# Gates and the short convolution's factor of the last 128 tokens move into the head-pair iterations

**Profiler page.** The page is one execution under the profiler, slowest core; times in us unless marked ns, Lnnn a source line. Parts: engine busy times, 40 slices in busy tenths (PEclk is TensorE's granted clock), DMA queues, the critical chain, the costliest instruction groups (busy, mean ns, idle before and its releaser), DMA issues.

```text
span 621.8 us, 8764 instructions; the slowest of 8 cores (616.0 to 621.8 us)
## 1 busy us (share of the span) xinstructions
PE 590.4 (95%) x3378; PEld 504.9 (81%) x3378; DVE 503.1 (81%) x793; ACT 344.9 (55%) x433; POOL 33.9 (5%) x61
## 2 busy tenths in 40 slices
PE   4899999999999999999999999998778999999996
PEld 2899989889989889889888887876557977888884
DVE  3763996986995985958949999989979768999995
ACT  5654743425443425235425248767676667877784
POOL 2320200100000100100101000000000000000000
PEclk9899999999999999999999999999889999999999
DMA  8911542613722613404215139999999989999950
GB/s 252 298 43 62 180 136 69 202 37 102 238 69 68 198 42 101 138 34 170 70 58 183 66 134 313 312 286 311 304 334 303 328 283 294 323 336 334 320 189 34
DMA packets 33420, 117.42 MB, mean 189 GB/s; under 512 B 4625, under 2 KB 4785, under 8 KB 33362
## 3 DMA queue, kind: packets, MB, share of 16 engines
q1 hardware_dynamic: 31104, 112.74, 56.1%
q0 software_dynamic: 2128, 3.96, 2.6%
q10 hardware_dynamic: 146, 0.16, 0.1%
HBM read 116.16 MB, written 0.66 MB: 188 GB/s over the span
## 4 chain that ended last, share of the span: by engine, by line
PE 73%; DMA 13%; DVE 10%; ACT 3%; issue 1%; SPq 0%; DVEq 0%
PE ps L356 28%; PE ps L389 17%; PE ps L373 10%; DMA raw_early<-wt 9%; PE ps L370 6%; PE ps L448 5%; DMA w_raw<-wt 4%; PE ps L667 3%; DVE w_lo L334 3%; PE ps L652 2%; DVE u_acc L1245 1%; DVE u_odd L1245 1%; ACT w_hi L329 1%; PE ps L572 1%; PE ps L654 1%
## 5 line engine op out<-in xcount | busy, mean ns | idle before, releaser
L329 ACT ACTIVATE w_hi<-w_raw 128x1024 fp32r<-128x1024 f32 x115 | 120.7, 1057 | 43.6 <-PE ps L373 23.1
L334 DVE TENSOR_TENSOR w_lo<-w_raw,w_hi 128x1024 fp32r<-128x1024 f32 x112 | 135.0, 1218 | 9.3 <-ACT w_hi L329 8.8
L356 PE MATMUL ps<-h_a,w_hi 128*128 128x512 f32 (+1 forms) x304 | 89.6, 380 | 2.4 <-DVE h_a L458 2.4
L373 PE MATMUL ps<-h_b,w_hi 128*128 128x256 f32 (+2 forms) x384 | 91.7, 317 | 0.0
L356 PE MATMUL ps<-h_b,w_hi 128*128 128x512 f32 (+1 forms) x304 | 86.9, 371 | 0.0
L356 PEld LDWEIGHTS ps<-h_a,w_hi 128*128 128x128 f32 x304 | 54.9, 193 | 12.6 <-DVE h_a L458 2.9
L370 PE MATMUL ps<-h_b,w_lo 128*128 128x128 f32 (+2 forms) x384 | 65.1, 251 | 0.0
L356 PEld LDWEIGHTS ps<-h_b,w_hi 128*128 128x128 f32 x304 | 54.8, 188 | 11.0
L370 PEld LDWEIGHTS ps<-h_b,w_lo 128*128 128x128 f32 x384 | 60.9, 188 | 0.0
L373 PEld LDWEIGHTS ps<-h_b,w_hi 128*128 128x128 f32 x384 | 58.8, 192 | 0.0
L389 PE MATMUL ps<-w_hi,n_t 128*128 128x512 f32 x176 | 57.7, 399 | 0.0
(11 more groups left out here) (223 smaller groups left out, 1120.2 us busy)
## 6 DMA issues: line engine op xcount, KB each, us to landing
w_raw<-wt SPq DMA_DIRECT2D x115, 512.0 KB, 4.7
raw_mid<-wt SPq DMA_DIRECT2D x35, 512.0 KB, 15.7
raw_more<-wt SPq DMA_DIRECT2D x28, 512.0 KB, 15.7
raw_early<-wt SPq DMA_DIRECT2D x12, 512.0 KB, 21.8
xin<-x SPq DMA_DIRECT2D x8, 512.0 KB, 12.4
raw_late<-wt SPq DMA_DIRECT2D x7, 512.0 KB, 9.4
raw_last<-wt SPq DMA_DIRECT2D x6, 512.0 KB, 9.9
row<-rows POOLq DMA_DIRECT2D x5, 512.0 KB, 10.1
```

The source lines that it names most:

```text
L329: act.activation(weights(n)[HI], raw(n), ACT.Copy).then_inc(w_hi_done, 1)
L334: eng.tensor_tensor(lo, raw(n), hi.bitcast(F32), ALU.subtract).then_inc(w_lo_p if by_pool(n) else w_lo_v, 1)
L356: last = pe.matmul(o, w[a][:, kd * P:(kd + 1) * P], moving(i, kd, b), start=(kd == 0 and a == b), stop=(kd == KD - 1 and a == LO))
L373: last = pe.matmul(both, w[HI][:, block], moving(kd), start=(kd == 0), stop=(kd == KD - 1))
```

**Starting point.**

| what | value |
|---|---|
| median of 3 runs | 624.75 us |
| profiled execution, its own time | 623.59 us |
| its span on the slowest core, core 2 | 621.8 us |
| TensorE busy | 590.4 us (95%) |
| VectorE busy | 503.1 us (81%) |
| ScalarE busy | 344.9 us (55%) |
| read from DRAM | 116.16 MB, 188 GB/s over the span |
| chain of waits | PE 73%, DMA 13%, DVE 10%, ACT 3% |

**Task.**

```
def hybrid_mixer(h, w_in, ...):                 # h: 1024 x 1024, normalized tokens
    z = einsum("btd,de->bte", h, w_in)
    (a_b, a_c, a_u, q, k, v, f_logit, c_val, c_gate, g_a, g_b, g_c) = split_columns(z)
    y_a = (a_b * causal_conv(a_c * a_u, conv_a)) @ w_out_a          # 3 taps
    o   = forgetting_attention(q, k, v, log_sigmoid(f_logit + b_forget))   # 16 heads of 64
    y_b = o @ w_out_b
    u   = causal_conv(c_val * sigmoid(c_gate), conv_c) + conv_c_bias       # 31 taps
    y_c = silu(layer_norm(u)) @ w_out_c
    ga, gb, gc = split(sigmoid([g_a, g_b, g_c] + b_gate))
    return (ga * y_a + gb * y_b + gc * y_c) @ w_o
```

**Change tried.** The three gates' 24 tiles are used in the iterations of pairs 2, 3 and 4. Their sums with the bias are written to DRAM (`gate_rows`) from `prob`'s second half, and read back for the merge. The factor a_b is no longer made block by block in column form: eight tiles, regrouped by a strided load, make it in row form in iteration 5, followed by eight transposes. The convolutions are made earlier, and the layer norm of the long convolution's branch lies in iterations 5 and 6. After the last pair's scores come OA (its products around that pair's attention steps), OC and OB; before, the order was OB, OA, OC. OB is now loaded in half tiles. The core of the diff:

```diff
-BRANCHES = [[1], [2, 3]] + [[e + 2] for e in range(2, PAIRS - 2)] + [[]]
+BRANCHES = [[1], [2, 3], [4], [5, 6], [7], [], []]
+CONV_FIRST, CONV_LATE, LATE_TAPS = {0: 0, 1: 1, 2: 2, 3: 4, 4: 5, 5: 7}, {2: 3, 4: 6}, 26
+GATES = {2: W_GB, 3: W_GC, 4: W_GA}
+E_AB = 5
-T_GB, T_GC, T_GA = use(W_GB, KD), use(W_GC, KD), use(W_GA, KD)
-T_OB, T_OA, T_OC = use(W_OB, KD), use(W_OA, KD), use(W_OC, KD)
-T_O = T_OC + KD
+T_OA, T_OC, T_OB = use(W_OA, KD), use(W_OC, KD), use(W_OB, KD)
+T_O = T_OB + KD
-N_MID, N_MORE, N_MEM_T, N_LATE = T_GB + 10, T_OB + 18, T_O + 4, T_FF + 14
+N_MID, N_MORE, N_MEM_T, N_LATE = T_OA + 10, T_OC + 22, T_O + 4, T_FF + 14
...
+        gate_rows = nc.dram_tensor("gate_rows", (len(GATES), P, D), F32, kind="Internal").ap()
...
+            if T_AB <= n < T_AB + KD:
+                k = n - T_AB
+                sp.dma_start(raw(n).rearrange("p (e c) -> p e c", e=PAIRS),
+                             wt[W_AB:W_AB + PER_PAIR * (PAIRS - 1) + 1:PER_PAIR, :, k * P:(k + 1) * P]
+                             .rearrange("e p c -> p e c")).then_inc(done, 16)
...
+                if n == T_OA + 11:
+                    sp.wait_ge(gate_moved, 16 * len(GATES))
+                    sp.dma_start(gate[2][:, :], gate_rows[2, :, :]).then_inc(gate_moved, 16)
+                if n == T_OC + 8:
+                    sp.wait_ge(s_ready, 2 * PAIRS)
+                    for g in (1, 0):
+                        sp.dma_start(gate[g][:, :], gate_rows[g, :, :]).then_inc(gate_moved, 16)
...
-                pe.wait_ge(cg_ready, e + 1)
-                last_tokens(T_A[e] + 2, psum[3][:, HALF:], P)
...
+            for e in range(PAIRS - 1):
+                queries(e + 1)
+                if e == E_AB + 1:
+                    pe.wait_ge(ab_copied, 1)
+                    transposes(pe, psum[0], prob[:, 1, :], KD).then_inc(ab_trans, 1)
+                scores(e)
+                keys(e + 1)
                 for h in range(2):
                     prob_transposes(e, h)
+                values(e + 1)
                 outputs(e)
+                value_transposes(e + 1)
+                for b in BRANCHES[e]:
+                    branch_c(b)
+                    branch_a(b)
+                if e in GATES:
+                    pe.wait_ge(k_lo, e + 2)
+                    own_gemm(pe, T_G[e], KD, psum[0], own)
+                if e == E_AB:
+                    pe.wait_ge(k_lo, e + 2)
+                    own_gemm(pe, T_AB, KD, psum[0], own, ready_ab)
+            scores(PAIRS - 1)
+            pe.wait_ge(v_lo, PAIRS)
+            own_gemm(pe, T_OA, KD, psum[1], lambda k: block(y_t, k), ready_oa)
+            outputs(PAIRS - 1)
...
+            pe.wait_ge(z_lo, 1)
+            half_gemm(pe, T_OC, KD, psum[3], lambda k: block(z_t, k))
...
+                    if e - 1 in GATES and h:
+                        act.wait_ge(gate_moved, 16 * (list(GATES).index(e - 1) + 1))
                     act.activation(prob[:, h, :], psum[2 + h][:, :], ACT.Exp, bias=nmax[:, h:h + 1],
                                    accum_out=prob_sum[:, h:h + 1]).then_inc(e_ready, 1)
...
+                if e in GATES:
+                    splits.before(T_G[e] + KD)
+                    act.wait_ge(g_added, list(GATES).index(e) + 1)
+                    act.dma_start(gate_rows[list(GATES).index(e), :, :], prob[:, 1, :]).then_inc(gate_moved, 16)
```

More of the change, by code:

```diff
@@ L94 @@
 T_END = n
-use(len(TILE_AT), T_END - len(TILE_AT))
-NEXT = T_Q[1:] + [T_GC]
+use(W_OC + KD, T_END - len(TILE_AT))
+NEXT = T_Q[1:] + [T_OA]
 C_CONVC = 0
@@ L108 @@
 R_MIX, R_GATE_B, R_GATE_C, R_GATE_A, R_MEM, R_X, R_FF, R_OUT = range(8)
+R_GATES = dict(zip(GATES, (R_GATE_B, R_GATE_C, R_GATE_A)))
 RAW, SPLIT = 5, 6
@@ L213, in build @@
                 z_t = sb("z_t", [P, KD, 2, P], R32, scope=s9)
+                with ExitStack() as s4:
+                    y_t = sb("y_t", [P, KD, 2, P], R32, scope=s4)
                 mem_in = sb("mem_in", [P, MB, D], scope=s9)
@@ L318, in load_tile @@
                 sp.wait_ge(gemm_done, T_XV + KD // 2)
-            sp.dma_start(raw(n), wt[TILE_AT[n]]).then_inc(w_loaded[raw_slot(n)], 16)
+            done = w_loaded[raw_slot(n)]
+            if T_AB <= n < T_AB + KD:
[3 more added lines that the diff above has]
+                             .rearrange("e p c -> p e c")).then_inc(done, 16)
+            elif T_OB <= n < T_OB + KD:
+                i, c = divmod(n - T_OB, KD // 2)
+                sp.dma_start(raw(n).rearrange("p (k c) -> p k c", k=2),
+                             wt[W_OB + 2 * c:W_OB + 2 * c + 2, :, i * HALF:(i + 1) * HALF]
+                             .rearrange("k p c -> p k c")).then_inc(done, 16)
+            else:
+                sp.dma_start(raw(n), wt[TILE_AT[n]]).then_inc(done, 16)
         def weights(n):
@@ L548, in _ @@
                     pool.dma_start(c_rows, c_st.bitcast(F32)).then_inc(c_saved, 16)
+                if e - 1 in GATES:
+                    pool.wait_ge(v_trans, e + 1)
+                    load_row(R_GATES[e - 1])
             pool.wait_ge(v_trans, PAIRS)
[L551 to L556, removed]
             load_row(R_MEM)
@@ L572, in _ @@
                 last = pe.matmul(o, ones[0:1, :], u_flat[0:1, i * HALF:(i + 1) * HALF], start=True, stop=True)
-            last.then_inc(gain_ps, 1)
+            last.then_inc(gain_spread, 1)
             pe.wait_ge(const_done, 6)
@@ L606, in keys @@
             def keys(e):
+                if e - 2 in GATES:
+                    pe.wait_ge(g_added, list(GATES).index(e - 2) + 1)
+                if e == E_AB + 2:
+                    pe.wait_ge(y_ready, 1)
                 column_products(pe, T_K[e], halves(psum[0]), window_half).then_inc(gemm_done, 1)
@@ L699, in column_sums, with ready_ab @@
                 last.then_inc(done, 1)
-            def ready_ga(k):
-                if k == 0:
[L703 to L707, removed]
-            pe.wait_ge(const_r, 2)
-            for e in range(PAIRS):
-                if e + 1 < PAIRS:
-                    queries(e + 1)
-                scores(e)
[L714 to L718, removed]
+            def ready_ab(k):
+                if k == 1:
+                    pe.wait_ge(conv_done, KD)
+                    pe.wait_ge(pt_lo, 2 * E_AB + 2)
+                    column_sums(psum[3][:, 0:P], u_acc, mean_ps)
+                if k == 6:
+                    pe.wait_ge(sq_ready, 1)
+                    column_sums(psum[3][:, HALF:HALF + P], u_sq_early, var_ps)
@@ new lines, in ready_oa @@
+            def ready_oa(k):
+                if k == 0:
+                    pe.wait_ge(y_lo, 1)
+                if k == 6:
+                    for h in range(2):
+                        prob_transposes(PAIRS - 1, h)
+            pe.wait_ge(const_r, 2)
+            for e in range(PAIRS - 1):
+                queries(e + 1)
+                if e == E_AB + 1:
+                    pe.wait_ge(ab_copied, 1)
+                    transposes(pe, psum[0], prob[:, 1, :], KD).then_inc(ab_trans, 1)
+                scores(e)
+                keys(e + 1)
@@ L980, in gate_exp @@
                 act.activation(c_sig[:, :], c_sig[:, :], ACT.Exp, scale=-1.0).then_inc(cg_exp, 1)
-                splits.before(T_A[e] + 3)
+                splits.before(T_A[e] + 2)
             splits.before(T_K[0] + 1)
@@ L998, in _ @@
                     if e + 1 == PAIRS:
-                        splits.before(T_GC + h)
+                        splits.before(T_OA + h)
                     act.wait_ge(m_ready, 2 * e + h + 1)
@@ L1008, in _ @@
                 else:
-                    load_table(ACT.Sqrt)
-                    splits.before(T_GC + KD - 1)
+                    load_table(ACT.Sigmoid)
+                    act.wait_ge(zl_ready, KD)
+                    act.activation(u_sq[:, :, :], u_acc[:, :, :], ACT.Sigmoid).then_inc(zs_ready, 1)
+                    splits.before(T_OA + 5)
                 for h in range(2):
@@ L1020, in _ @@
                 else:
[L1021 to L1029, removed]
+                    splits.before(T_OA + 6)
+                    act.wait_ge(z_ready, 1)
+                    rounded(act, z_t[:, :, HI, :], u_acc[:, :, :], z_hi)
+                    splits.before(T_OA + KD)
                 act.wait_ge(pv_done, e + 1)
@@ L1036, in _ @@
                         gate_exp(b)
[L1037 to L1053, removed]
-            act.activation(u_sq[:, :, :], u_acc[:, :, :], ACT.Sigmoid).then_inc(zs_ready, 1)
-            splits.before(T_OA + 4)
-            act.wait_ge(z_ready, 1)
-            rounded(act, z_t[:, :, HI, :], u_acc[:, :, :], z_hi)
+                if e == E_AB + 1:
+                    act.wait_ge(y_ready, 1)
+                    rounded(act, y_t[:, :, HI, :], a_y[:, :, :], y_hi)
@@ new lines, in _ @@
+                if e in GATES:
+                    splits.before(T_G[e] + KD)
+                    act.wait_ge(g_added, list(GATES).index(e) + 1)
+                    act.dma_start(gate_rows[list(GATES).index(e), :, :], prob[:, 1, :]).then_inc(gate_moved, 16)
```

(150 more changed lines are left out.)

79 lines of the change are left out of this document (29 added, 50 removed).

**After the run.** Change in run time: +5.4%.

The kernel with the change takes 658.24 us, median of 4 runs (655.63 to 670.76), against 624.14 us before: 1.054 times as long, 95% interval 1.050 to 1.057. Forecast was 613 us.

The account below looks back on a forecast made before the run. TensorE was to set the pace ahead of the tail, weight transfers in it, TensorE again from about 481 us. 624.75 - 12.2 (tail) - 2.6 (a_b) + 3 (new waits) = 613 us, range 603 to 627.

Parts of the forecast that it names:

- 12.2 us of idle time and lowered clock in the tail: Two stretches after 420 us: TensorE idle 6.4 and 2.9 us, lowered clock about 3 us; the change removes most of it.
- 2.6 us of the a_b products: Short convolution's factor: row form 1.40 us instead of 1.84 us; eight tiles save 3.5 us, less 0.9 us for transposes.
- 3 us of new waits: Last pair's softmax, covered by six tiles (8.4 us), and its split factors, covered by two; estimated at 3 us.
- only moves: 24 gate tiles go from the loading stretch to the iterations, where transfers have room; their matrix work was only to move.
- the limit: Tail loading begins 31 us later and is 35 us shorter, so the last transfer lands only about 4 us sooner.
- the one that the forecast names: First load into the late-opened buffers, leaving at 370.1 us, after which weight transfers were to set the pace.
- the 10 us of gain that the forecast let through: In the tail, only some 10 us of TensorE's lag behind the loads could go.
- The rival that was named: Gate stores delay next pairs' second exponentials: three waits of about 8 us, ending at 637 us; slower by over 2%: 0.09.

**Why the prediction was wrong.**

The forecast was 613 us, from 12.2 us of idle time and lowered clock in the tail, and 2.6 us of the a_b products, less 3 us of new waits. Measured were 658 us against 624 us.

**The main cause: the gates' sums came late in VectorE's order, and the keys waited for them.** The step that failed is the one that said the matrix work "only moves" and priced all new waits at 3 us, for the last pair's softmax and split factors alone; waits around the moved gates were put at nothing. The moved work brought 22.0 us of them. Each gate's products and the keys after them use one PSUM tile, so the keys wait until VectorE has added the bias. In VectorE's program that sum stands behind the splits of six weight tiles past the gate, and the last of these had not landed. TensorE waited these 22.0 us in three places (4.4, 4.6 and 12.9 us), and the granted clock of those stretches fell to 0.83, 0.83 and 0.67. With the sum moved ahead of four of these splits, and ScalarE's store of it likewise, the kernel took 633.0 us instead of 657.6 us: 24.6 of some 34 us are this order. ScalarE's store moved along with the sum, but without any stores the kernel still took 650.8 us, so the store alone is not the cause.

**The second cause: the gathered a_b loads, priced at nothing.** Eight loads collect each tile in pieces of 512 bytes. Their median from issue to landing was 13.5 us, against 5.8 us of the plain loads of that part of the kernel. With the sum early and these tiles read whole the kernel took 624.5 us, 8.5 us less than with the sum early alone; one run stands behind it. The two causes overlap in the third and longest wait, where the late sum waited for a gathered tile: taken in the other order, whole tiles alone gave 16 us (641.4 us, one run) and the early sum then 17 us. The Trainium skill, in "Perfetto Trace Analysis", section "DMA Optimizations", says that DMAs under 2 KB have a marked overhead per transfer; taking the pieces of one row for these, the loads here agree, with 13.5 against 5.8 us. "DMA: Bandwidth & Descriptors" of the Trainium skill, section "Specifications", has 512 bytes as the least transfer for line rate. Here loads in pieces of just that size took more than twice as long to land, and the measurement decides, whatever the reason. The same page of the Trainium skill, section "Latency and other measured facts", reports copies at half rate where the rows of neighbouring partitions stand 4 MiB apart. Here it is the pieces of one row that stand eight tiles of 512 KB apart, and no run separates this from the size of the pieces.

**The gain of 12 us in the tail did not come.** This step, that 24 tiles fewer to load remove most of TensorE's idle time there, failed too. From the last pair's scores to the end the kernel was 27.7 us shorter in the mean of the cores, and 26.0 us of that are work that no longer stands there: 22.4 us for 16 tiles of products and 3.6 us for the layer norm's column sums. TensorE's idle time in this part stayed, 18.6 us before and 17.9 us after; in one stretch of 20 us it still lost 5.3 us at a clock of 0.83, with the transfer engines busy all the time. The forecast had named the limit, that the stretch of loading starts later by nearly as much as it gets shorter. The stretch did get some 38 us shorter, near the 35 us that it had reckoned, but began some 67 us later instead of 31, since the waits in the iterations came on top. (The first load into the buffers opened late left at 367 us before, 3 us ahead of the one that the forecast names.) Still, without those waits the kernel only came back to 624.5 us, so the 10 us of gain that the forecast let through were missing by themselves. Part of why is the traffic that was added: without the three gate reads the kernel with the early sum took 627.0 and 629.7 us instead of 633.0 us, and with OB read in rows of 4 KB instead of 2 KB 628.75 us, though this lowered the mean of the cores by only 0.6 us. What makes up the rest of the idle time, 15.8 us of it even without the reads, stays open, and so does whether the two gains add up with whole a_b tiles.

**The saving on a_b was there.** The factor a_b was to cost 1.40 us a tile in row form instead of 1.84 us in column form. An iteration with one block and no gate took 41.9 us before and 40.1 us after, by the small loads that follow each pair's scores, so the block's column products of about 1.8 us did leave it. With whole tiles and the early sum the row form's eight tiles took 11.2 us and their transposes 0.9 us, as forecast. In the changed kernel these tiles came where the gathered loads were late, and the saving did not show in its time.

**The rival that was named, a store that holds the next exponential, was there but was not the cause.** Named was that each gate must be stored before the next pair's second exponential may overwrite it, with 637 us as its end. ScalarE did wait 12.1 us for the three stores, but without stores the kernel still took 650.8 us and TensorE still waited 20.2 us for the sums; with the sum early ScalarE didn't wait for a store at all.

**What to carry to other kernels.**

When a group of products moves to another place, follow its whole consumer chain there: which buffer it fills, who needs that buffer next, and at which place in the consuming engine's program the freeing instruction stands. Prefetching work on an in-order engine, such as splitting tiles ahead, must not stand ahead of the instruction that frees the bottleneck's buffer, since it then waits for transfers that nobody needs yet. And moving tiles out of a stretch bound by transfers takes their products out of it too: here both got shorter together, and the idle time stayed at some 18 us. Count what the consumer loses as well as the bytes, and count reads that are added (here 2 to 5 us for three tiles).

**What the runs showed of the hardware that was not expected.**

- A 512 KB tile gathered in pieces of 512 bytes took the queue's issue a median of 3.49 us and landed after 13.5 us, against 5.8 us of plain tiles, in a part of the kernel where the transfer engines were about 0.7 busy. In the same 20 us with the sum early, gathered tiles gave 171 GB/s at a share of 0.69, whole tiles 288 GB/s at 0.83.
- Waits of TensorE cost more than their length. After a wait of 12.9 us a pair of matmuls took 1.22 us, and a like pair 4.6 us later 0.63 us. The clock is at one of its two levels, 2.4 or 1.2 GHz; the granted clock of 0.67 in that stretch of 20 us is about 13 us at the lower one, some 10 us of it inside the wait and the rest in the work behind it. By the granted clock in stretches of 2 us some 14 us of products ran at the lower level behind the three waits, which adds an estimated 7 us to the 22.0 us waited. Where the waits were taken away the clock of these stretches was 1.00.
